# RMS norm factors from a square root and a reciprocal, in place of a logarithm and an exponential

### What does this kernel compute?

```python
def rms_norm(x, g=None):
    xf = x.astype(jnp.float32)
    y = xf * lax.rsqrt(jnp.mean(xf * xf, axis=-1, keepdims=True) + NORM_EPS)
    if g is not None:
        y = y * g.astype(jnp.float32)
    return y.astype(x.dtype)

def layer(x, cond, p, ctx):
    mod = (jax.nn.silu(cond) @ p['w_mod'] + p['b_mod'])[:, None, :]
    shift1, scale1, gate1, shift2, scale2, gate2 = jnp.split(mod, 6, axis=-1)
    h = rms_norm(x, p['norm1_g']) * (1 + scale1) + shift1
    out, ctx_out = mixer(h, p, ctx)
    x = x + gate1 * out
    h2 = rms_norm(x, p['norm2_g']) * (1 + scale2) + shift2
    x = x + gate2 * (jnp.square(jax.nn.relu(h2 @ p['w_ff1'])) @ p['w_ff2'])
    return x, ctx_out
...
    y_sample = rms_norm(xs, final_norm_g)
```

### What does the change do?

The factor of a half norm is the square root of the mean square on ScalarE, then a reciprocal in place on VectorE, ahead of the products with it. The square root's table is loaded once ahead of a layer's norms, and the loads of the logarithm's table between the halves are dropped. The first norm of the kernel (both halves at once) and the norms within the mixer keep logarithm and exponential. The last norm of the kernel has the change.

```diff
+ROOT = "sqrt_and_others"
...
             def half_norm_factor(h, n, layer):
                 act.wait_ge(meansq, e.at(meansq, n, layer))
-                rsqrt(R[:, half_cols(h)], ps[:, 4 + h, 0:HALF], e.link).then_inc(rstd, 1)
+                fn(R[:, half_cols(h)], ps[:, 4 + h, 0:HALF], ACT.Sqrt, bias=eps).then_inc(rstd, 1)
...
                 half_norm_factor(HALVES[0], 2 * b + 1, e.layer)
-                if b == 1 and e.layer + 1 == DEPTH:
-                    act.preload_act_table_set(LN)
...
-                        if p == 0 and k == 4:
-                            act.preload_act_table_set(LN)
                         if p == 0 and k == 5:
                             half_norm_factor(HALVES[1], 2 * b + 2, e.layer)
...
-                act.preload_act_table_set(LN)
+                act.preload_act_table_set(ROOT)
                 for q in range(OUT_TILES - 2):
...
                 for f in range(FF_BLOCKS):
-                    if f == 1:
-                        act.preload_act_table_set(LN)
...
+            def factor(b, p):
+
+                dve.wait_ge(rstd, e.at(rstd, 2 * b + p + 1))
+                cols = half_cols(HALVES[p])
+                e.link(v.reciprocal(R[:, cols], R[:, cols]))
+
...
                 for p in range(2):
-                    dve.wait_ge(rstd, e.at(rstd, 2 * b + p + 1))
+                    factor(b, p)
                     for k in range(KT + ahead):
...
             for p, h in enumerate(HALVES):
-                dve.wait_ge(rstd, e.at(rstd, 3 + p))
+                factor(1, p)
                 for k in range(KT):
```

### What did one profiled run look like?

The page is one execution under the profiler, slowest core; times in us unless marked ns, Lnnn a source line. Parts: engine busy times, 40 slices in busy tenths (PEclk is TensorE's granted clock), DMA queues, the critical chain, the costliest instruction groups (busy, mean ns, idle before and its releaser), DMA issues.

```text
span 2050.9 us, 34098 instructions
## 1 busy us (share of the span) xinstructions
PE 1979.8 (97%) x13988; PEld 1811.0 (88%) x13988; DVE 1207.2 (59%) x2087; ACT 943.7 (46%) x1740; POOL 276.6 (13%) x225
## 2 busy tenths in 40 slices
PE   6999999999999999999999999999999999999997
PEld 3995688999888999999989856889999899999997
DVE  4245688756468273746563366887564755646464
ACT  5535544534366162524455355454442743535262
POOL 1000000232012130403100000003220202121210
PEclk9999999999999999999999999999999999999999
DMA  9210001344523424242532100113453222213131
GB/s 369 74 52 12 1 27 53 122 161 135 185 78 112 144 88 147 75 139 89 169 110 67 39 11 1 39 58 129 151 168 132 62 83 66 91 62 103 62 96 59
DMA packets 53035, 195.92 MB, mean 96 GB/s; under 512 B 6032, under 2 KB 8144, under 8 KB 52112
## 3 DMA queue, kind: packets, MB, share of 16 engines
q1 hardware_dynamic: 49408, 174.61, 25.7%
q0 software_dynamic: 3472, 19.14, 2.6%
HBM read 187.79 MB, written 5.93 MB: 94 GB/s over the span
## 4 chain that ended last, share of the span: by engine, by line
PE 86%; DVE 7%; ACT 3%; DMA 2%; issue 2%; SPq 0%; ACTq 0%; DVEq 0%
PE ps L747 40%; PE ps L899 23%; PE ps L919 3%; PE ps L814 2%; PE ps L1065 2%; PE ps L928 2%; PE ps L765 2%; PE ps L852 2%; PE ps L1041 2%; PE ps L1095 2%; PE ps L1070 1%; DVE w_lo_parts L1693 1%; DMA w_raw<-in_stream 1%; ACT scratch L1513 1%; DVE scratch L2101 1%
## 5 line engine op out<-in xcount | busy, mean ns | idle before, releaser
L1693 DVE TENSOR_TENSOR w_lo_parts<-w_raw,w_hi_parts 128x512 fp32r<-128x512 f32 x546 | 403.8, 759 | 240.2 <-ACT w_hi_parts L1279 142.2
L1279 ACT CAST w_hi_parts<-w_raw 128x512 fp32r<-128x512 f32 x300 | 174.5, 619 | 455.4 <-PE ps L747 414.3
L747 PE MATMUL ps<-hid_hi_parts,w_hi_parts 128*128 128x320 f32 x1216 | 280.3, 312 | 0.9 <-issue 0.6
L747 PE MATMUL ps<-hid_hi_parts,w_lo_parts 128*128 128x320 f32 x1216 | 277.0, 309 | 0.0
L747 PE MATMUL ps<-hid_lo_parts,w_hi_parts 128*128 128x320 f32 x1216 | 277.0, 309 | 0.0
L1891 DVE SCALAR_TENSOR_TENSOR x<-ps,modulation,x 128x128 f32<-128x128 f32 (+2 forms) x216 | 81.7, 434 | 317.6 <-PE ps L747 317.6
L747 PEld LDWEIGHTS ps<-hid_hi_parts,w_hi_parts 128*128 128x128 f32 x1216 | 201.9, 188 | 23.9 <-issue 21.8
L1283 ACT CAST w_hi_parts<-w_raw 128x512 fp32r<-128x512 f32 x246 | 148.5, 621 | 136.6 <-PE ps L747 60.7
L747 PEld LDWEIGHTS ps<-hid_hi_parts,w_lo_parts 128*128 128x128 f32 x1216 | 203.3, 188 | 0.0
L747 PEld LDWEIGHTS ps<-hid_lo_parts,w_hi_parts 128*128 128x128 f32 x1216 | 203.3, 188 | 0.0
L899 PE MATMUL ps<-h_hi_parts,w_hi_parts 128*128 128x320 f32 x548 | 170.0, 310 | 0.0
(11 more groups left out here) (334 smaller groups left out, 4036.6 us busy)
## 6 DMA issues: line engine op xcount, KB each, us to landing
w_raw<-in_stream SPq DMA_DIRECT2D x312, 512.0 KB, 3.8
scratch<-in_first SPq DMA_DIRECT2D x10, 512.0 KB, 14.0
small_weights<-in_small POOLq DMA_DIRECT2D x2, 2048.0 KB, 10.7
h_scratch<-in_first SPq DMA_DIRECT2D x6, 512.0 KB, 17.0
x<-in_xT POOLq DMA_DIRECT2D x2, 1280.0 KB, 11.3
x<-in_xT POOLq DMA_DIRECT2D x8, 320.0 KB, 4.4
x_kept<-x POOLq DMA_DIRECT2D x8, 320.0 KB, 2.5
x<-x_kept POOLq DMA_DIRECT2D x8, 320.0 KB, 4.4
```

Of the source, the lines that this page charges most:

```text
L747: ins = mm(out[:, h, :], weight(w, s, k), a[:, k, h * HALF:(h + 1) * HALF], start=(first and n == 0), stop=(last and n == 2))
L1279: copy(place(wh, r), raw_half(s, n)).then_inc(w_hi, 1)
L1693: return tt(dst, full, hi.bitcast(F32), ALU.subtract)
```

### How fast was the old version?

| | |
|---|---|
| time, median of 3 | 2052.89 us (2051.81 to 2057.48) |
| profiled execution | 2052.7 us, span 2050.9 us |
| TensorE busy | 1979.8 us, 97% |
| VectorE busy | 1207.2 us, 59% |
| ScalarE busy | 943.7 us, 46% |
| chain that ended last | PE 86%, DVE 7%, ACT 3%, DMA 2%, issue 2% |

### Did it help?

New time over old: 1.0065, so slower.

The changed kernel takes 2067.58 us (median of 5 runs, 2065.52 to 2070.24) against 2053.39 us before (5 runs). The ratio is 1.0065, with a 95% interval of 1.0050 to 1.0081, so it is 10 to 17 us slower. Its profiled execution took 2069.43 us, with a span of 2066.8 us.

What follows compares the result with a forecast made beforehand. TensorE was taken to bound the kernel, waiting in each norm for VectorE and ScalarE. Norms of +4.4, +3.5 and +3.5 us and an end of +2.5 came to about +14: 2066 us, range 2048 to 2071.

Steps and rivals of the forecast that it cites:

- The shorter work of ScalarE gains little: In the norms: little of ScalarE's dropped load of 1.28 us and merged passes lies on the path.
- a wait of 0.71 us: Second half of a norm: VectorE's wait for ScalarE's two loads and exponential, counted as saved.
- The reciprocal's length: VectorE, ahead of every half norm's products: a 128x320 reciprocal between 0.48 and 4.9 us, taken as 2.7.
- The cost of a norm: Three norms: +4.4 us in the first, +3.5 in each of the two whose matmuls run on behind.
- the prediction's own rule: A norm costs two reciprocals less 0.71 us and some slack; the end pays two plus a hidden wait, less about 3.5.
- The end: Kernel end: saves two loads and a pass, about 3.5 us, but pays two reciprocals and a hidden wait: +2.5 us.
- a wait that had been hidden: Kernel end: a previously hidden wait that is now paid beside two reciprocals, within the +2.5 us.
- The sum: Three norms and the kernel's end together: +14 us with a reciprocal of 2.7 us.
- the slack that was not there: In the norms: some slack subtracted from the cost of two reciprocals, besides 0.71 us; no separate size given.
- The way to the other side: Reciprocal is one pass, norms come out even, the end gains 2 us: 2050 us; no separate chance given.

### Why was the prediction right?

The main cause of the loss is the length of VectorE's reciprocal: 2.15 us for 128x320, eight times in series ahead of all the products of a half norm. Without the reciprocals the changed kernel took 2048.42 us, with a pass of 0.48 us in their place 2051.75, and with them 2067.58, where the kernel before took 2053.39 to 2054.48. In the traces three norms (from the mean square of the first half to the next stage's matmuls) and the last one (to the end of the kernel) take 17.5 us more in all with the reciprocals than without, and 8 x 2.15 is 17.2.

- **The shorter work of ScalarE gains little: right.** The prediction read it from a factor that was ready before VectorE had finished an add, and from a wait of 0.71 us. Measured with the reciprocals left out, dropping the loads and the second pass is worth 5.0 us in all, 2.8 of it at the end of the kernel and 0.55 to 0.84 in each of three norms. ScalarE's busy time fell by 21.8 us, so about three quarters of the saved time lay off the path.
- **The reciprocal's length: right in kind, mis-sized.** The only reciprocal in the trace before was of one column, 163 ns. The prediction took the middle between one pass (0.48 us) and 14 ns more at every column (4.9 us), 2.7 us; it measured 2.15. The Trainium skill, "VectorE: DVE Perf Modes", section "First, the fixed hardware budget", names a repeat count of 8; the trace does not agree with an estimate of eight passes, for its 6.2 ns a column are about six of the 1.05 ns of a tensor-tensor.
- **The cost of a norm: the sum right, the terms off.** +4.4 us was said for the first of the three norms and +3.5 for the two whose matmuls run on behind; measured +3.75, +3.60 and +3.71. By the prediction's own rule, 2.15 us would have made them about 3.3 and 2.4. So the step that failed is that TensorE's later matmuls would hide about 1 us in two norms: all three cost the same, since the second half's products start 3.7 us later (18.05 us behind the first half's mean square after, 14.33 before) and TensorE's last matmuls wait for them.
- **What it left out: the clock.** TensorE waits about 2.9 us in place of 1.1 for its first matmul of the next stage, and the mean square that gates the second factor ran at the lower of the two granted levels, 2.05 to 2.15 us in place of 1.07. It did so in all six norms of the two kernels with reciprocals, and in one of nine without; that the longer wait causes it is argued from this count. In the changed kernel part of it is hidden: VectorE waits 0.42 us there. With reciprocals added to the kernel before, where a table load follows, by an estimate nearly all of it shows, and the loss was 20.5 us by the ratio for 17.2 us of reciprocals.
- **The end: right in sign, too high.** +2.5 us was said and +1.45 measured; with 2.15 in place of 2.7 the rule gives 1.4. Its gain of about 3.5 us, less some 0.6 for a wait that had been hidden, stood against 2.8 measured without the reciprocals.
- **The sum: right, partly by offsets.** +14 us was said on 2052.89, a time of 2066, and the measured ratio gives 13.3 us (10 to 17). In the traces the three norms and the end carry 12.5 of it. The reciprocal taken too long put 4.4 us too much into the sum (8 x 0.55), and the slack that was not there left out 3.0 (9.5 by the prediction's rule at 2.15 us, against 12.5); that these offset each other is luck.
- **The way to the other side**, a reciprocal of one pass and a time of 2050 us, is what the kernel with a pass of 0.48 us in place showed: 2051.75 us, with the three norms within 0.25 us of those before and the end 1.85 us shorter. So the length of one instruction decided the sign.

What stays open: 3.4 us of the two profiles' difference lie outside the norms. They go with a drop of the granted clock in the mixer of both layers, which the kernel without reciprocals shows in one layer of two, and which neither the kernel before nor the two other kernels of the experiments show. But the kernel with reciprocals on logarithms has 2.1 us outside the norms without such a drop, so the cause stays open. Open too is why the clock falls at the mean square in one norm without the longer wait.

### What carries over to other kernels?

Price an operation that moves to another engine by its length at the size that it will have; a row of it at one column says next to nothing, and here 163 ns became 2146. Ask then where it stands: work taken from ScalarE's side was mostly hidden behind VectorE's add, while the new instruction stood in series on VectorE ahead of everything that waited, so that eight of them cost their full length. With the reciprocals left out, the dropped loads and passes gained about 5 us; a kernel that takes the inverse root without a long pass on VectorE and keeps this gain was not tried. The Trainium skill, "ScalarE: Activation LUTs", section "Table sets: the hidden batching unit", names a table set that holds both logarithm and exponential; no run here uses it.

### What did the runs show of the hardware that was not expected?

- VectorE's reciprocal costs 6.2 ns a column in float32: 2146 ns for 128x320, against 484 for a tensor-tensor of that shape.
- ScalarE's square root out of PSUM takes 527 ns for 128x320, near the 521 of the logarithm before it, so what ScalarE saves is the loads of 1283 ns (fourteen for eight factors) and a second pass of about 470 ns each.
- A longer wait of TensorE can cost a second time where the next short matmuls stand on the path: with waits of about 3 us ahead, the four matmuls of a mean square ran at the lower clock, 2.05 to 2.15 us, in six norms of six; with waits of 1.1 to 1.3 us, at the full one, 1.07 us, in eight of nine.
- The same stretch of the mixer, in which the five kernels do not differ, ran at a clock of 1.00 in seven of its ten places in the five profiles and at about 0.5 in three, there 3.0 us longer (11.6 in place of 8.6).
